# A decoder block on one core: three more gate pairs by seven products, shorter head turns, second buffers for keys and bias

## The chip, the core and the metric

The kernel runs on one core of a Trainium2 chip. The metric is the device time of one execution in microseconds (us); below, TensorE (PE in the rows), DVE (VectorE), ACT (ScalarE), POOL (GpSimd) and SP (SyncE, which issues the DMAs) are the core's engines. Each runs its own instruction list in order and waits on semaphores.

## What is computed

A hybrid decoder block for 1024 tokens of 1024 channels, in float32:

```python
q, k, v, cb, cc, ch, g_conv, g_attn = split(x @ w_in)
y_conv = cb * causal_width3_filter(cc * ch, conv_w)
y_attn = sliding_window_attention(q, k, v, sinks)   # 16 query heads, 4 key heads of 64, window 128, ALiBi
merged = sigmoid(g_conv) * y_conv + sigmoid(g_attn) * y_attn
x = layer_norm(alpha * x + merged @ w_out)
x = layer_norm(alpha * x + (silu(x @ w_gate) * (x @ w_up)) @ w_down)
```

## The kernel before

Every factor of a matrix product is split into a high and a low part (`_hi`, `_lo`, in the fp32r format), and a product is three matmuls per depth tile: high by high, high by low, low by high. ACT writes the high parts with a copy; POOL subtracts to get the low parts of weights (L667 in the head stage, L698 in the pairs, L757 in the output stage), DVE those of activations.

The stages follow each other on TensorE:

1. A prologue: x is transposed, keys and values are projected.
2. The seven-product stage. `CONV_PAIRS` lists pairs of 128-channel tiles, (cc, ch) or (gc, cb) of tile j. `conv_product` multiplies the two tiles of a pair with all 1024 tokens as a 2 x 2 block product with seven instead of eight block products (7 x 4 depth tiles x 3 matmuls of 128x512). POOL's `conv_weights` forms sums and low parts, ACT's `conv_pair_act` high parts and tanh, DVE's `conv_pair` the combined blocks, the filter taps and the gates. Before, there are 12 pairs: (cc, ch) of all eight j, and (gc, cb) of the four even j.
3. The head stage, one turn for each of the four key heads (k). A unit is one weight tile by one half of the tokens: 8 depth tiles (slots), 24 matmuls. `HEAD_TILES` and `UNITS` give the units of a turn: attention gates ga (4 units), for k in `PLAIN` also the (gc, cb) tiles of odd j = 2k + 1 (4 units), and queries q of the next head (4 units). Before, all four k are in `PLAIN`. Each turn also has the attention of its head: 8 token blocks b, one in `STEP[k]` slots (12 with gc and cb, 8 without). `PE_STEPS` puts three pieces of a block between the depth tiles of the units: `scores` at slot 0 of the block (8 matmuls), `turn` (8 transposes of the normalised exponents, L1960) and `values` (4 matmuls, L1973). In the first block of a head each piece has half its size, since there is no block before it.
4. The output stage: 16 units (8 tiles by two halves of the tokens), `project_out`, the first eight with the last attention blocks woven in. In index 9, after two depth tiles, comes `mean(0)`, a matmul on the channel sum of the first half.
5. The feed-forward part and the second normalisation, which the change leaves alone.

What orders the work around the change: for TensorE, ACT, DVE and POOL a list of (slot, step, number), sorted by slot (`PE_STEPS`, `ACT_STEPS`, `DVE_STEPS`, `POOL_STEPS`). The slot is no time: each engine takes its steps in that order and waits in each for what the step needs. `block_at(b, later, later_of_short)` is the start of block b in slots plus an offset, with another offset for turns of 8 units; `unit_end(u)` and `out_end(v)` are the ends of units.

The steps of an attention block b: TensorE scores; DVE `softmax` (scores into `sc` with the bias, L1454, and the minimum, L1457); ACT four `exponents` (L1006); DVE `normalise` (reciprocal L1462, product L1464); TensorE transposes; ACT `probs_high` (`pt_hi`) and DVE `probs_low` (`pt_lo`, L1472); TensorE values; ACT `values_low` (`o_lo`) and DVE `gate_attention` (L1483, L1486). Scores live in one buffer, so scores of block b wait until DVE has taken those of b - 1. At the end of a half head POOL's `merge` adds the gated attention to the convolution.

The next head's preparation: low query copies by DVE (L1432) after each q unit; `value_rows`; `keys` (ACT's high copies, DVE's low parts, L1404); `bias` (four instructions of DVE, L1413, and the sink column). Value rows have two buffers; keys and bias have one, so their steps stand behind the last block of the head before, where they wait for its scores and its softmax:

```python
[(-28 if k == 0 else block_at(NB * k - 1, 4.5), "keys", k) for k in range(NKV)],
[(-27 if k == 0 else block_at(NB * k - 1, 8.5, 7.7), "bias", k) for k in range(NKV)],
```

The scores of the first block of the first head wait for 8 low query copies (`q_lo_s`, two for each q unit). In the output stage DVE's `x_sum` (L1491) makes the sum of the residual x out of its high and low parts, eight tiles for each half, and `out_sum` (L1540) adds a product unit to it; POOL's `channel_sum` (L746) adds the finished tiles up. POOL's list ends with low parts of output weights 8, channel sum 6, weights 9, channel sum 7, weights 10 and so on. SP loads weights v when the low part of weights v - 2 is made.

Of the kernel before, what the change touches and what calls it, by code (L numbers as in the profile page):

```python
# [55 lines left out]
PLAIN = (0, 1, 2, 3)  # L56
# [71 lines left out]
def scheduled(*groups):  # L128
# [7 lines left out]
                  + [(block_at(b, 20, 15), "values", b) for b in BLOCKS])  # L136
# [9 lines left out]
    [(block_at(b, 21.2, 16.1), "values", b) for b in BLOCKS],  # L146
    [(-30 if k == 0 else block_at(NB * k - 1, 1.5), "keys", k) for k in range(NKV)],
    [(-31 if k == 0 else TURN_AT[k] - 30.1, "value_rows", k) for k in range(NKV)],
# [12 lines left out]
    [(block_at(b, 22.2, 17.2), "values", b) for b in BLOCKS],  # L161
    [(-28 if k == 0 else block_at(NB * k - 1, 4.5), "keys", k) for k in range(NKV)],
    [(-27 if k == 0 else block_at(NB * k - 1, 8.5, 7.7), "bias", k) for k in range(NKV)],
    [(-29 if k == 0 else TURN_AT[k] - 29.2, "value_rows", k) for k in range(NKV)],
# [8 lines left out]
    [(LAST_TURN + 115 + 1.6 * m, "x_second", m) for m in range(DT)])  # L173
# [5 lines left out]
    [(block_at(NB * k + 3, 25, 20), "merge_first", k) for k in range(NKV)],  # L179
    [(block_at(NB * k + 7, 25.5, 20.5), "merge_second", k) for k in range(NKV)],  # L180
# [29 lines left out]
def build(nc, x, w_in, conv_w, sinks, w_out, ln1_g, ln1_b, w_gate, w_up, w_down, ln2_g, ln2_b, out):  # L210
    ctx = ExitStack()
    with ctx:  # L212
# [47 lines left out]
        with ExitStack() as st:  # L260
# [9 lines left out]
            sb(st, "under_m_lo", [P, DT * HALF - NB * 2 * HD])  # L270
# [61 lines left out]
        def value_rows(k):  # L332
            return vs if k % 2 else vs_even

# [312 lines left out]
        def _(pool):  # L647
# [122 lines left out]
            out_low_part(8)  # L770
            channel_sum(0, 6)
            out_low_part(9)
# [97 lines left out]
        def _(act):  # L870
# [138 lines left out]
            def keys_high(k):  # L1009
                if k:  # L1010
                    act.wait_ge(scores_s, NB * k)
                else:
                    act.wait_ge(k_copied, 4)
                rows = slice((k % 2) * HD, (k % 2 + 1) * HD)
                for to in range(2):
                    act.activation(ks_hi[to * HD:(to + 1) * HD], kst[rows, k // 2], ACT.Copy).then_inc(prep_act, 1)
# [257 lines left out]
        def _(dve):  # L1274
# [125 lines left out]
            def keys_low(k):  # L1400
                dve.wait_ge(prep_act, 3 * k + 3)
                rows = slice((k % 2) * HD, (k % 2 + 1) * HD)
                for to in range(2):
                    dve.tensor_tensor(ks_lo[to * HD:(to + 1) * HD], kst[rows, k // 2], fp(ks_hi[rows]),  # L1404
                                      ALU.subtract).then_inc(prep_dve, 1)

            def bias_of(k):

                if k:
                    dve.wait_ge(soft_s, SOFT * NB * k)  # L1410
# [768 lines left out]
```

## Time and profile before

| | us |
|---|---|
| median of three runs | 1372.82 |
| lowest and highest run | 1371.51, 1373.48 |
| the profiled execution | 1372.48 |
| its span, first to last instruction | 1370.7 |

| engine | busy us | share of the span | instructions |
|---|---|---|---|
| TensorE, matmuls | 1344.4 | 98% | 6506 |
| DVE | 845.0 | 62% | 1167 |
| ACT | 526.8 | 38% | 973 |
| POOL | 728.1 | 53% | 487 |

The span is what the trace covers; the execution's own time is 1.8 us longer and is what the runs are compared by. Busy time of TensorE is the union of its matmuls, whose ends are modelled: a matmul of 128x512 is drawn 0.38 us long while the next one starts 0.22 us after it. How fast TensorE really goes is read from the count of matmuls in a stretch and from the granted clock (1.00 is full speed).

### The profile page before, as it was taken

The page shows a single profiled execution, that of the slowest core. Times are in us where ns is not written, and L with a number is a line of the kernel's source. Part 1 is how long each engine was busy: PE and PEld are TensorE (multiplying, and loading weights), DVE is VectorE, ACT ScalarE, POOL GpSimd, SP SyncE. Part 2 cuts the span into 40 slices and gives each one's busy share as a digit, 9 for nine tenths or more (in the row PEclk, how much of TensorE's full clock was granted, in tenths as well). Part 3 has the DMA queues.
Part 4 walks back from the last instruction along what each step waited for, and adds up shares of the span by engine and source line. Part 5 has one row for each costly group of instructions (what it writes and reads, how often), then busy time and mean ns, then how long its engine had stood idle before and what let it go on. Part 6 is the DMA issues. An engine that isn't in the chain of part 4 may idle for free. (4 is left out here: it accounts for less than half of the span.)

```text
span 1370.7 us, 18062 instructions
## 1 busy us (share of the span) xinstructions
PE 1344.4 (98%) x6506; PEld 1178.2 (86%) x6506; DVE 845.0 (62%) x1167; ACT 526.8 (38%) x973; POOL 728.1 (53%) x487
## 2 busy tenths in 40 slices
PE   9999999999999999999899999999999999999997
PEld 8888888878888888888688888888888888888886
DVE  5666555555777867897677844645446454464547
ACT  6422322234555655656155332331323313233143
POOL 5588788621222222225784584754747547475474
PEclk9999999999999999999999999999999999999999
DMA  6121112221111111112420131211212112111113
GB/s 185 56 62 56 51 55 62 62 62 32 32 32 47 46 32 31 32 46 78 117 67 31 46 93 33 63 56 56 69 34 63 57 53 69 38 61 59 50 54 123
DMA packets 128816, 80.58 MB, mean 59 GB/s; under 512 B 8816, under 2 KB 123504, under 8 KB 128752
## 3 DMA queue, kind: packets, MB, share of 16 engines
q1 hardware_dynamic: 128752, 79.73, 19.5%
q8 instruction: 39, 0.64, 0.2%
q14 instruction: 25, 0.20, 0.1%
HBM read 75.53 MB, written 4.19 MB: 58 GB/s over the span
## 5 line engine op out<-in xcount | busy, mean ns | idle before, releaser
L816 POOL TENSOR_TENSOR w_lo<-raw,w_hi 128x512 fp32r<-128x512 f32 x80 | 110.2, 1378 | 204.1 <-ACT w_hi L1189 204.1
L667 POOL TENSOR_TENSOR w_lo<-raw,w_hi 128x1024 fp32r<-128x1024 f32 x28 | 70.2, 2507 | 225.1 <-ACT w_hi L875 215.9
L1647 DVE TENSOR_TENSOR res<-res,ps 128x512 f32<-128x512 f32 x128 | 87.1, 686 | 60.1 <-PE ps L1818 60.1
L1816 PE MATMUL ps<-hid_hi,wd_hi 128*128 128x512 f32 x320 | 121.5, 380 | 0.1
L1817 PE MATMUL ps<-hid_lo,wd_hi 128*128 128x512 f32 x320 | 121.3, 379 | 0.0
L1818 PE MATMUL ps<-hid_hi,wd_lo 128*128 128x512 f32 x320 | 121.3, 379 | 0.0
L2109 PE MATMUL ps<-act_hi,w_hi 128*128 128x512 f32 x320 | 121.3, 379 | 0.0
L2110 PE MATMUL ps<-act_lo,w_hi 128*128 128x512 f32 x320 | 121.3, 379 | 0.0
L2111 PE MATMUL ps<-act_hi,w_lo 128*128 128x512 f32 x320 | 121.3, 379 | 0.0
L1816 PE MATMUL ps<-act_hi,w_hi 128*128 128x512 f32 x272 | 104.5, 384 | 0.0
L1817 PE MATMUL ps<-act_lo,w_hi 128*128 128x512 f32 x272 | 103.1, 379 | 0.0
L1818 PE MATMUL ps<-act_hi,w_lo 128*128 128x512 f32 x272 | 103.1, 379 | 0.0
L2109 PE MATMUL ps<-a_hi,w_hi 128*128 128x512 f32 x240 | 91.0, 379 | 0.0
L2110 PE MATMUL ps<-a_lo,w_hi 128*128 128x512 f32 x240 | 91.0, 379 | 0.0
L2111 PE MATMUL ps<-a_hi,w_lo 128*128 128x512 f32 x240 | 91.0, 379 | 0.0
L698 POOL TENSOR_TENSOR w_lo<-raw,w_hi 128x512 fp32r<-128x512 f32 x48 | 68.3, 1424 | 34.3 <-ACT w_hi L910 34.3
L816 POOL TENSOR_TENSOR w_lo<-w_sum,w_hi 128x512 fp32r<-128x512 f32 x60 | 80.8, 1355 | 8.5 <-ACT w_hi L1189 8.3
L1803 PE MATMUL ps<-act_hi,w_hi 128*128 128x512 f32 x208 | 83.5, 401 | 1.3 <-ACT w_hi L916 1.3
L1804 PE MATMUL ps<-act_lo,w_hi 128*128 128x512 f32 x208 | 81.1, 390 | 0.0
L1189 ACT ACTIVATE w_hi<-raw 128x512 fp32r<-128x512 f32 x80 | 49.8, 622 | 71.2 <-POOL raw L828 50.6
L1006 ACT ACTIVATE exps<-sc,neg_m 128x257 f32<-128x257 f32 (+1 forms) x128 | 63.6, 497 | 28.9 <-DVE neg_m L1457 25.8
L1928 PE MATMUL ps<-x_hi,w_hi 128*128 128x512 f32 x192 | 72.8, 379 | 0.0
(254 smaller groups left out, 3599.6 us busy)
## 6 DMA issues: line engine op xcount, KB each, us to landing
raw<-in_w_in SPq DMA_DIRECT2D x28, 512.0 KB, 3.8
raw<-in_w_in SPq DMA_DIRECT2D x48, 256.0 KB, 3.0
raw<-in_w_gate SPq DMA_DIRECT2D x40, 256.0 KB, 2.8
raw<-in_w_up SPq DMA_DIRECT2D x40, 256.0 KB, 3.1
raw_d<-in_w_down SPq DMA_DIRECT2D x20, 512.0 KB, 3.4
raw<-in_w_out SPq DMA_DIRECT2D x16, 512.0 KB, 3.9
xs<-in_x SPq DMA_DIRECT2D x8, 512.0 KB, 6.8
out<-rows SPq DMA_DIRECT2D x7, 512.0 KB, 2.7
```

The source lines that it names most:

```text
L667: pool.tensor_tensor(w_lo[:, slot], raw[:, slot], fp(w_hi[:, slot]), ALU.subtract).then_inc(w_lo_s, 1)
L816: pool.tensor_tensor(wide(ring(w_lo, n)), src, fp(wide(ring(w_hi, n))), ALU.subtract).then_inc(pl_s, 1)
L1647: dve.tensor_tensor(tile, tile, bank, ALU.add).then_inc(add_s, 1)
L1803: pe.matmul(bank, w_h(t), folded(a_hi(t)), start=(t == 0), stop=False)
L1804: pe.matmul(bank, w_h(t), folded(a_lo(t)), start=False, stop=False)
L1816: pe.matmul(bank, w_h(t), hi, start=(t == 0), stop=False)
L1817: pe.matmul(bank, w_h(t), lo, start=False, stop=False)
L1818: last = pe.matmul(bank, w_l(t), hi, start=False, stop=(t == tiles - 1))
L1928: pe.matmul(out, hi, b_hi, start=(t == 0 and not on), stop=False, skip_group_check=True)
L2109: pe.matmul(out, hi, b_hi, start=(t == 0 and not on), stop=False, skip_group_check=True)
L2110: pe.matmul(out, hi, b_lo, start=False, stop=False, skip_group_check=True)
L2111: last = pe.matmul(out, lo, b_hi, start=False, stop=(t == 3), skip_group_check=True)
```

## The change

`PLAIN` shrinks from all four heads to the last one. So (gc, cb) of j = 1, 3 and 5 become pairs of the seven-product stage (15 in place of 12), and the turns of heads 0 to 2 have 8 units and 8 slots a block; the last turn keeps 12. In turns of 8 units, values come 18 slots after their block's scores (7 behind the transposes at 11), the steps that follow them are shifted with them, and on DVE they now stand between the softmax and the normalising of block b + 2. Keys and bias get second buffers, for even heads, in space that is free until the output stage, and their preparation is cut into pieces that are spread over blocks 2 to 6 of the turn before. The first scores wait for 6 low query copies. In the output stage the x sums of the second half go behind the sums of output tiles 6 and 7 on DVE, and POOL makes the low part of output weights 9 ahead of channel sums 6 and 7.

```diff
...
-PLAIN = (0, 1, 2, 3)
+PLAIN = (3,)
 CONV_PAIRS = []
...
 PE_STEPS = sorted([(block_at(b, 0), "scores", b) for b in BLOCKS] + [(block_at(b, 14, 11), "turn", b) for b in BLOCKS]
-                  + [(block_at(b, 20, 15), "values", b) for b in BLOCKS])
+                  + [(block_at(b, 20, 18), "values", b) for b in BLOCKS])
...
     [(block_at(b, 15.2, 12.1), "turn", b) for b in BLOCKS],
-    [(block_at(b, 21.2, 16.1), "values", b) for b in BLOCKS],
-    [(-30 if k == 0 else block_at(NB * k - 1, 1.5), "keys", k) for k in range(NKV)],
-    [(-31 if k == 0 else TURN_AT[k] - 30.1, "value_rows", k) for k in range(NKV)],
+    [(block_at(b, 21.2, 19.1), "values", b) for b in BLOCKS],
+    [(-30 if k == 0 else block_at(NB * k - 6, 8.1), "keys", k) for k in range(NKV)],
+    [(-31 if k == 0 else block_at(NB * k - 7, 8.1), "value_rows", k) for k in range(NKV)],
     [(LAST_TURN + 14 + 4 * m, "mix_first", m) for m in range(6)],
...
     [(block_at(b, 16.2, 13), "turn", b) for b in BLOCKS],
-    [(block_at(b, 22.2, 17.2), "values", b) for b in BLOCKS],
-    [(-28 if k == 0 else block_at(NB * k - 1, 4.5), "keys", k) for k in range(NKV)],
-    [(-27 if k == 0 else block_at(NB * k - 1, 8.5, 7.7), "bias", k) for k in range(NKV)],
-    [(-29 if k == 0 else TURN_AT[k] - 29.2, "value_rows", k) for k in range(NKV)],
+    [(block_at(b, 22.2, 20.2), "values", b) for b in BLOCKS],
+    [(-29 if k == 0 else block_at(NB * k - 6, 4.6, 4.1), "value_rows", k) for k in range(NKV)],
+    [(-28.5 + to / 4 if k == 0 else block_at(NB * k - 5 + to, 4.6, 4.1), f"keys{to}", k) for k in range(NKV)
+     for to in range(2)],
+    [(-27.5 + g / 4 if k == 0 else block_at(NB * k - 3 + g, 4.6, 4.1), f"bias{g}", k) for k in range(NKV)
+     for g in range(2)],
+    [(-27 if k == 0 else block_at(NB * k - 1, 8.5, 7.7), "sink", k) for k in range(NKV)],
     [(LAST_TURN + 14.8 + 4 * m, "mix_first", m) for m in range(6)],
...
     [(LAST_TURN + 113.2 + 0.1 * (m - 6), "mix_second", m) for m in (6, 7)],
-    [(LAST_TURN + 115 + 1.6 * m, "x_second", m) for m in range(DT)])
+    [(out_end(DT - 2) + 0.4, "x_second", 0)],
+    [(out_end(DT - 1) + 0.4 + 0.1 * m, "x_second", m) for m in range(1, DT)])
...
     [(unit_end(last_unit(len(HEAD_TILES) - 2 + v)) + 1.5, "out_weight", v) for v in range(2)],
-    [(block_at(NB * k + 3, 25, 20), "merge_first", k) for k in range(NKV)],
-    [(block_at(NB * k + 7, 25.5, 20.5), "merge_second", k) for k in range(NKV)],
+    [(block_at(NB * k + 3, 25, 23), "merge_first", k) for k in range(NKV)],
+    [(block_at(NB * k + 7, 25.5, 23.5), "merge_second", k) for k in range(NKV)],
     [(out_end(v - 2) + 1.5, "out_weight", v) for v in range(2, DT)],
...
             vs_even = sb(st, "vs_even", [P, NB, 2 * HD], F32R)
-            sb(st, "under_m_lo", [P, DT * HALF - NB * 2 * HD])
+            ks_hi_even = sb(st, "ks_hi_even", [P, S], F32R)
+            ks_lo_even = sb(st, "ks_lo_even", [P, S], F32R)
+            bias_even = sb(st, "bias_even", [P, G, 2 * P])
             q_st = sb(st, "q_st", [P, G, S], F32R)
...
             return vs if k % 2 else vs_even
+
+        def keys_of(k):
+            return (ks_hi, ks_lo) if k % 2 else (ks_hi_even, ks_lo_even)
+
+        def bias_of(k):
+            return bias if k % 2 else bias_even
...
             out_low_part(8)
+            out_low_part(9)
             channel_sum(0, 6)
-            out_low_part(9)
             channel_sum(0, 7)
...
             def keys_high(k):
-                if k:
-                    act.wait_ge(scores_s, NB * k)
-                else:
+                if k == 0:
                     act.wait_ge(k_copied, 4)
+                if k > 1:
+                    act.wait_ge(scores_s, NB * (k - 1))
                 rows = slice((k % 2) * HD, (k % 2 + 1) * HD)
                 for to in range(2):
-                    act.activation(ks_hi[to * HD:(to + 1) * HD], kst[rows, k // 2], ACT.Copy).then_inc(prep_act, 1)
+                    act.activation(keys_of(k)[0][to * HD:(to + 1) * HD], kst[rows, k // 2], ACT.Copy).then_inc(prep_act, 1)
...
-            def keys_low(k):
+            def keys_low(k, to):
                 dve.wait_ge(prep_act, 3 * k + 3)
                 rows = slice((k % 2) * HD, (k % 2 + 1) * HD)
-                for to in range(2):
-                    dve.tensor_tensor(ks_lo[to * HD:(to + 1) * HD], kst[rows, k // 2], fp(ks_hi[rows]),
-                                      ALU.subtract).then_inc(prep_dve, 1)
-
-            def bias_of(k):
-
-                if k:
-                    dve.wait_ge(soft_s, SOFT * NB * k)
-                for g in range(G):
-                    slope = float(np.float32(2.0 ** (-8.0 * (G * k + g + 1) / NQ)))
-                    dve.scalar_tensor_tensor(out=bias[:, g], in0=negdist[:], scalar=slope, in1=mask[:],
-                                             op0=ALU.mult, op1=ALU.add).then_inc(prep_dve, 1)
+                hi, lo = keys_of(k)
+                dve.tensor_tensor(lo[to * HD:(to + 1) * HD], kst[rows, k // 2], fp(hi[rows]),
+                                  ALU.subtract).then_inc(prep_dve, 1)
+
+            def fill_bias(k, g):
+
+                if k > 1:
+                    dve.wait_ge(soft_s, SOFT * NB * (k - 1))
+                slope = float(np.float32(2.0 ** (-8.0 * (G * k + g + 1) / NQ)))
+                dve.scalar_tensor_tensor(out=bias_of(k)[:, g], in0=negdist[:], scalar=slope, in1=mask[:],
+                                         op0=ALU.mult, op1=ALU.add).then_inc(prep_dve, 1)
+
+            def sink_column(k):
                 dve.tensor_scalar(sc[:, :, 2 * P:], snk[:, G * k:G * (k + 1)].rearrange("p (g o) -> p g o", o=1), -1.0,
...
                 dve.scalar_tensor_tensor(out=sc[:, :, lo:2 * P], in0=scores_ps[:, :, lo:], scalar=-SCALE,
-                                         in1=bias[:, :, lo:], op0=ALU.mult, op1=ALU.subtract).then_inc(soft_s, 1)
+                                         in1=bias_of(b // NB)[:, :, lo:], op0=ALU.mult,
+                                         op1=ALU.subtract).then_inc(soft_s, 1)
                 soft_done(b, 1)
...
                     gate_attention(n)
-                elif step == "keys":
-                    keys_low(n)
-                elif step == "bias":
-                    bias_of(n)
+                elif step in ("keys0", "keys1"):
+                    keys_low(n, int(step[4]))
+                elif step in ("bias0", "bias1"):
+                    for g in range(2):
+                        fill_bias(n, 2 * int(step[4]) + g)
+                elif step == "sink":
+                    sink_column(n)
                 elif step == "value_rows":
...
                     pe.wait_ge(prep_dve, 8 * k + 3)
-                    pe.wait_ge(q_lo_s, 8 * k + (4 if k else 8))
+                    pe.wait_ge(q_lo_s, 8 * k + (4 if k else 6))
                 if n == 4:
...
                 keys = slice(max(n - 1, 0) * P, (n + 1) * P)
+                k_hi, k_lo = keys_of(k)
                 for g in range(G):
                     dst = scores_ps[:, g, (P if n == 0 else 0):]
-                    pe.matmul(dst, q_st[:, g, blk(n)], ks_hi[:, keys], start=True, stop=False)
-                    last = pe.matmul(dst, q_st[:, g, blk(n)], ks_lo[:, keys], start=False, stop=True)
+                    pe.matmul(dst, q_st[:, g, blk(n)], k_hi[:, keys], start=True, stop=False)
+                    last = pe.matmul(dst, q_st[:, g, blk(n)], k_lo[:, keys], start=False, stop=True)
                 last.then_inc(scores_s, 1)
...
```

## Rows read from the trace of the kernel before

**Rows 1.** The page, busy time by engine.

```profile
PE 1344.4 (98%) x6506; PEld 1178.2 (86%) x6506; DVE 845.0 (62%) x1167; ACT 526.8 (38%) x973; POOL 728.1 (53%) x487
```

**Rows 2.** Windows (start:end, length; busy by engine; then granted clock, DMA).

```profile
57.30:275.80 218.50, 218.50 (x1014) 191.33 (x1013) 121.52 (x145) 62.91 (x104) 172.91 (x129) 1.00 0.20 58
299.40:306.20 6.80, 6.25 (x19) 5.37 (x20) 2.47 (x5) 2.02 (x9) 2.35 (x1) 0.50 0.26 77
395.00:398.40 3.40, 3.40 (x11) 2.77 (x10) 1.53 (x4) 0.50 (x1) 1.40 (x1) 0.50 0.00 0
478.00:563.50 85.50, 83.05 (x444) 73.77 (x443) 63.65 (x92) 47.85 (x110) 19.80 (x8) 1.00 0.13 38
674.80:681.70 6.90, 6.20 (x13) 4.30 (x14) 0.00 (x0) 1.06 (x1) 5.48 (x4) 0.51 0.46 133
```

**Rows 3.** Timeline at the first scores (start, length, instruction, [idle before it]).

```profile
293.22 1.41 DVE L1432 TENSOR_TENSOR q_st<-ps,q_st 64x512 fp32r<-64x512 f32 x2 [3.04 <-ACT q_st L989]
298.40 1.41 DVE L1432 TENSOR_TENSOR q_st<-ps,q_st 64x512 fp32r<-64x512 f32 x2 [3.77 <-ACT q_st L989]
299.95 0.45 PE L1949 MATMUL ps<-ks_hi,q_st 128*128 128x128 f32 x1 [2.83 <-DVE q_st L1432]
```

**Rows 4.** TensorE's waits: total us, times, longest.

```profile
PE ps L1973 <- DVE pt_lo L1472: 7.4, 3, 2.5
```

**Rows 5.** Timeline of the output stage, POOL, DVE, ACT, TensorE.

```profile
660.99 1.66 POOL L746 TENSOR_TENSOR acc<-acc,res 128x512 f32<-128x512 f32 x1 [1.83 <-DVE res L1540]
669.64 3.46 POOL L746 TENSOR_TENSOR acc<-acc,res 128x512 f32<-128x512 f32 x1 [4.23 <-DVE res L1540]
673.07 2.33 POOL L757 TENSOR_TENSOR w_lo<-raw,w_hi 128x1024 fp32r<-128x1024 f32 x1
...
663.12 5.85 DVE L1491 TENSOR_TENSOR res<-act_hi,act_lo 128x512 f32<-128x512 f32 x6
669.49 2.48 DVE L1491 TENSOR_TENSOR res<-act_hi,act_lo 128x512 f32<-128x512 f32 x4
...
665.08 1.06 ACT L1072 ACTIVATE w_hi<-raw 128x1024 fp32r<-128x1024 f32 x1 [4.10 <-PE ps L1807]
...
675.50 0.77 PE L1816 MATMUL ps<-m_hi,w_hi 128*128 128x512 f32 x1 [4.56 <-issue]
```

**Rows 6.** DVE by line, third turn: count | busy us, mean ns | idle before.

```profile
L1472 DVE TENSOR_TENSOR pt_lo<-ps,pt_hi 128x512 fp32r<-128x512 f32 x15 | 9.6, 680 | 0.0
L1464 DVE TENSOR_TENSOR exps<-exps,rden 128x1024 f32<-128x1024 f32 x7 | 9.0, 1283 | 0.2
L1457 DVE TENSOR_REDUCE neg_m<-sc 128x4 f32<-128x1028 f32 x7 | 8.6, 1224 | 0.2
L1454 DVE SCALAR_TENSOR_TENSOR sc<-ps,bias 128x1024 f32<-128x1024 f32 x7 | 8.5, 1221 | 2.8 <-PE ps L1950 2.8
L1483 DVE TENSOR_TENSOR o_sum<-ps,o_lo 64x256 f32<-64x256 f32 x16 | 7.2, 453 | 2.2 <-ACT o_lo L1036 1.9
L1486 DVE SCALAR_TENSOR_TENSOR tga<-tga,o_sum 128x256 f32<-128x256 f32 x8 | 5.6, 706 | 0.3
L1432 DVE TENSOR_TENSOR q_st<-ps,q_st 64x512 fp32r<-64x512 f32 x8 | 5.5, 689 | 0.2
L1404 DVE TENSOR_TENSOR ks_lo<-kst,ks_hi 64x1024 fp32r<-64x1024 f32 x2 | 2.4, 1222 | 0.1
L1413 DVE SCALAR_TENSOR_TENSOR bias<-negdist,mask 128x256 f32<-128x256 f32 x4 | 1.4, 418 | 0.0
L1462 DVE RECIPROCAL rden<-rsum 128x4 f32<-128x4 f32 x8 | 1.4, 177 | 10.8 <-ACT exps L1006 10.8
L1437 DVE SCALAR_TENSOR_TENSOR res<-tgc,res 128x512 f32<-128x512 f32 x2 | 1.4, 692 | 1.5 <-ACT tgc L998 1.5
L1443 DVE TENSOR_TENSOR res<-ps,res 128x512 f32<-128x512 f32 x2 | 1.4, 682 | 0.0
```

## The prediction, made before the changed kernel was run

> **What bounds the kernel now.** I read the page first: TensorE is busy 98% of the span [rows 1], so time can go only where TensorE has fewer matmuls, waits less, or runs at its higher clock. Then the stages by windows [rows 2]. In the seven-product stage TensorE never stops: 218.5 us for 1014 instructions, 0.2155 us each at clock 1.00, while POOL works 172.9 us of it, DVE 121.5 and ACT 62.9; each has room. A 12-unit head turn (the third, 478.0 to 563.5) holds 83.05 us of TensorE work, and DVE is busy 63.65 us of 85.5. Three stretches run at clock 0.50, the lower of the two levels (1.2 of 2.4 GHz). Each begins during or soon after a TensorE wait: 2.83 us ahead of the first scores [rows 3], one of three waits of about 2.5 us for `pt_lo` at turn ends [rows 4], and 4.56 us in the output stage [rows 5]. The other two waits for `pt_lo` left no slow stretch (the third turn's window shows 1.00), so a gap near 2.5 us may or may not lower the clock, and a longer one did.
>
> The profiled execution took 1372.48 us (span 1370.7), 0.34 under the median of the three runs, 1372.82. I sum against 1372.48.
>
> **Three gates into pairs.** Three (gate, b) tile pairs leave the head turns, 4 units of 24 matmuls each, and become seven-product pairs of 84 matmuls. TensorE loses 3 x (96 - 84) = 36 matmuls: 36 x 0.2155 = **7.8 us gained**. A pair takes 84 x 0.2155 = 18.1 us; beside it lie on average 14.4 us of POOL, 10.1 of DVE and 5.2 of ACT ([rows 2] divided by 12 pairs). TensorE shows no wait over those 12, and a new pair has the neighbours that the old gate pairs have, so I cost the other engines at nothing; if POOL's cover went, a pair would cost what POOL exceeds 18.1 us by. The bytes loaded stay the same: four loads of 256 KB in place of two of 512 KB.
>
> **First scores.** The wait for eight low query copies becomes one for six. The sixth ends at 293.22 + 1.41 = 294.6, the eighth at 299.8 [rows 3]; TensorE arrives at 297.1. The 2.83 us go, and with them the slow stretch, in which 6.25 us of TensorE work [rows 2] took twice its time: 3.1 us. **5.9 us gained.** What is late next is softmax 0 on DVE, behind the eighth copy until 299.8; its transposes now lie 11 slots behind the scores, and half a block of softmax is done before.
>
> **Turn ends.** Here values of the last block wait for `pt_lo`, which on DVE stands behind the next head's bias, gate work and query copies. With second buffers keys and bias are spread over blocks 3 to 6, and values of the last block come 18 slots behind its scores, when `pt_lo` is already behind it on DVE. 7.4 us of waits [rows 4] and half of 3.40 us at clock 0.50 [rows 2] go: **9.1 us gained**. What these waits become is the next step.
>
> **Eight-unit turns.** Without gate units TensorE has 83.05 - 96 x 0.2155 = 62.4 us per turn, 7.8 a block. DVE has 63.65 less its four gate instructions (2 x 692 + 2 x 682 ns, 2.75 us) [rows 2, 6] = 60.9 us, so the two nearly tie and the place of the work decides. A full block costs DVE, by the means [rows 6], 1.22 (scores) + 1.22 (minimum) + 0.18 + 1.28 (normalising) + 2 x 0.68 (`pt_lo`) + 2 x 0.45 + 0.71 (gate) = 6.9 us. Query copies add 1.38 in blocks 5, 6, 7 and the next 0; keys 1.22 in blocks 3 and 4; bias 0.84 in 5 and 6. Over TensorE's 7.8 that is 0.3 + 0.3 + 1.3 + 1.3 + 0.6 (with the sink column) = 3.8 us. I add 0.95 where POOL's merge of the first half, which falls into block 5, holds up the normalising product of two SBUF operands. The slack: transposes are 11 slots behind scores, 11 x 3 x 0.2155 = 7.1 us, plus the next block's scores, two blocks' values and one block's transposes, 3.5 us of attention on TensorE ((62.4 - 192 x 0.2155) / 8 = 2.6 a block, and 0.9 more for values), 10.6; less 6.9, less 0.4 because a query copy waits for its unit and ACT: 3.3. So 3.8 + 0.95 - 3.3, about 1.4 us of waits a turn; the half block 0 and blocks 1 and 2 work the rest off. **3 x 1.4 = 4.2 us lost**, in gaps under 1 us, too short to lower the clock by the two gaps above that did not. The ends: nothing, if all fits, and no gain, since TensorE's work is already counted; and, if DVE's present idle time before the reciprocal (10.8 us a turn [rows 6]) stays whole, 60.9 + 10.8 - 62.4 = 9.3 a turn, 28 in all. I take a value near the lower end: gate work, 8 x 1.6 = 12.9 us a turn, is now ordered before the reciprocal and fills that idle time. ACT (47.85 us a turn [rows 2]) loses two gate activations and two weight splits.
>
> **Output stage.** TensorE's ninth unit (index 8) ends at 675.50 - 4.56 = 670.9; index 9 waits to 675.50 for its low weights, which POOL makes at 673.07, behind the channel sum of tile 6, which waited for DVE behind six x sums [rows 5]. In the new order POOL starts them when ACT's high part is there (665.08 + 1.06). DVE's first two x sums hold the port until about 666.6, so 666.6 to 668.9 for weights 9: in time. But now channel sums 6 and 7 stand behind them, and TensorE's mean, two steps into index 9 (670.9 + 1.3 = 672.2), waits for channel sum 7. DVE's x sum 8 waits for POOL to 668.9 and runs to 669.5; POOL does channel sum 6 to 670.7 while DVE adds output tile 7 out of PSUM; then DVE has seven x sums in a row, 7 x 0.62 = 4.3 us. The rows at 669.49 and 669.64 show four of them running through while POOL waits: its sum lasts 3.46 us and ends 1.13 us after the last of them. So channel sum 7 ends near 670.7 + 4.3 + 1.1 = 676.1, and TensorE waits 3.9 us where it waited 4.56, then runs slowly as now (6.20 us of work in the slow stretch [rows 2], 3.1 us). **0.7 us gained.** Ends: nothing or a loss of 1 if the slow stretch is longer; 7.7 (4.56 + 3.1) if the sums get through. The weights of index 10 and 11 come after channel sum 7 (678.4 and 680.8), before TensorE needs them.
>
> The Trainium skill (SBUF — State Buffer, section "Who interferes with whom") says that a DVE instruction with two SBUF inputs and a GpSimd instruction that reads SBUF exclude each other, and that the order of issue decides which one blocks. By that rule channel sum 7 would go ahead of the third x sum, and the sum would end at 1346.6. The row at 669.64 speaks against it, the row at 660.99 for it.
>
> **Sum.** 7.8 + 5.9 + 9.1 - 4.2 + 0.7 = 19.3; 1372.5 - 19.3 = **1353.2 us**.
>
> **Rivals.** *A: the output gap closes whole.* After one x sum POOL gets its turn, as it did at 660.99 between two `m_lo` instructions (1.66 us: a wait of about 0.4, then its work). Channel sum 7 then ends near 672.5, TensorE waits 0.3 us, the clock holds, and 6.6 us more go: 1346.6. Against it: the four x sums at 669.49 are the very instruction. 30%. *B: the short turns wait more.* If locks with POOL or late ACT parts cost another 2 to 4 us a turn, or one gap there lowers the clock (1.7 to 3.1 us), the time is 1357 to 1366. For it: DVE would be busy 98% of a turn; against it: 10.8 us of its waits have something to fill them. 15%. *C: slower.* The exponent chain stays serial: each block pays DVE's 6.9 us, its extra work and ACT's exponents unfilled. The turn becomes 60.9 + 10.8, and with the waits for `o_lo` (1.9 [rows 6]) 73.6 us, 11.2 over TensorE's 62.4, 33.6 in three turns against 23.5 gained elsewhere: 1382.6. It decides from 7.8 us of waits a turn, about 1 us in every block. 4%. *D: one of the removed waits hides another of its size* (the first scores behind keys or bias, say), 1366 to 1373. 3%. My forecast has 48%, and its own range is 1349 to 1357.
>
> **How the numbers follow.** The forecast, A with small waits in the turns (down to 1343), and most of B give 1343 to 1362. C and the worst of B lie above; A without any wait in the turns lies below. A measurement of this kernel tells 0.2%, 2.7 us, from no change. Faster 0.94, within it 0.02, slower 0.04.
>
> **What would show it.** Right: 6470 TensorE instructions; 15 pairs of 18.1 us; no wait before the first scores and clock 1.00 there; no `pt_lo` wait; short turns of 63 to 65 us with small waits of the transposes (L1960) for the normalised exponents near blocks 6 and 7; a wait at the mean matmul in the output stage, with a long POOL channel sum beside DVE's x sums. Wrong: waits in most blocks of the short turns, or new stretches at clock 0.50 there; a conv stage in which TensorE waits for POOL; no wait at the mean.

## The result, and the profile after

The changed kernel takes **1363.94 us** (median of 4 runs, 1362.72 to 1365.03); the kernel before took 1372.57 beside it. The ratio is 0.9937, 95% interval 0.992 to 0.9954. The gain is 8.6 us where 19.3 were forecast, and the time lies above the range. The profiled run took 1363.65 us, its span 1361.9, that of before 1370.7 [rows 1]: the sums below are made against these 8.8 us.

First the page's busy time by engine, then TensorE's waits (in total, times, longest), then windows: the pair stage; three stretches of a short turn's length, each begun in the middle of a turn (the last reaches into the 12-unit turn); and the slow stretch of the output stage (columns as in [rows 2]).

```profile
PE 1337.0 (98%) x6470; PEld 1167.1 (86%) x6470; DVE 875.7 (64%) x1185; ACT 534.6 (39%) x991; POOL 751.8 (55%) x514
```

```profile
PE ps L1978 <- DVE exps L1478: 6.6, 6, 1.9
PE ps L2031 <- DVE sq_acc L1514: 2.9, 1, 2.9
PE ps L1991 <- DVE pt_lo L1486: 2.3, 8, 0.5
...
PE ps L1820 <- ACT w_hi L887: 1.3, 1, 1.3
```

```profile
57.30:330.00 272.70, 272.70 (x1265) 238.66 (x1264) 147.81 (x177) 79.50 (x133) 212.51 (x161) 1.00 0.20 58
...
383.90:450.20 66.30, 63.55 (x347) 55.00 (x347) 63.37 (x88) 44.45 (x106) 13.91 (x7) 1.00 0.11 32
450.20:517.10 66.90, 63.64 (x347) 54.99 (x347) 63.90 (x88) 44.68 (x106) 14.53 (x7) 1.00 0.11 32
517.10:584.00 66.90, 64.17 (x347) 55.43 (x346) 59.87 (x89) 42.87 (x101) 16.14 (x7) 1.00 0.11 32
...
680.30:690.50 10.20, 9.38 (x30) 8.23 (x31) 2.05 (x4) 4.88 (x6) 9.55 (x6) 0.50 0.35 103
```

What is there to see: 6470 instructions, 36 fewer. 15 pairs in 272.70 us, 18.2 each, without a wait. The wait for `q_st` [rows 3] and the three of 2.5 us for `pt_lo` [rows 4] are gone, and so are their two slow stretches. New are short waits of the transposes for the normalised exponents (L1978) and of values for `pt_lo` (L1991), one of 1.3 us for the high part of a head weight at the end of the pair stage, and one of 2.9 us at the variance (L2031) with 10.20 us at clock 0.50 behind it, in place of 4.56 and 6.90 [rows 5, 2]. From the start of the ninth output unit to the second half's mean the kernel before takes 56.33 us (665.51 to 721.84) and the changed one 56.38 (656.70 to 713.08): the output stage is worth nothing. So, by the sum, the span's 8.8 us are 7.8 (pairs) + 5.9 (first scores) + 9.1 (turn ends) - 1.46 (the wait for the head weight: TensorE's next matmul starts 1.68 us behind the last in place of 0.22) + 0 - x, and x, what the three short turns lose, is **12.5 us**, where 4.2 were forecast. The list of waits shows 8.9 of it (6.6 + 2.3). It counts from the modelled end of a matmul, 0.16 us after the next one could have started, as with the head weight (1.30 listed, 1.46 lost), so it says too little where stops are many and short.

Where it is lost stands in the timeline of the first short turn, DVE first, POOL behind it (start, length, instruction, idle time before):

```profile
372.94 1.23 DVE L1478 TENSOR_TENSOR exps<-exps,rden 128x1024 f32<-128x1024 f32 x1
...
376.81 3.28 DVE L1416 TENSOR_TENSOR ks_lo<-kst,ks_hi 64x1024 fp32r<-64x1024 f32 x1
...
382.82 3.00 DVE L1478 TENSOR_TENSOR exps<-exps,rden 128x1024 f32<-128x1024 f32 x1
...
400.95 2.21 DVE L1478 TENSOR_TENSOR exps<-exps,rden 128x1024 f32<-128x1024 f32 x1
...
376.64 2.37 POOL L679 TENSOR_TENSOR w_lo<-raw,w_hi 128x1024 fp32r<-128x1024 f32 x1 [19.09 <-ACT w_hi L887]
382.39 2.35 POOL L679 TENSOR_TENSOR w_lo<-raw,w_hi 128x1024 fp32r<-128x1024 f32 x1 [3.38 <-ACT w_hi L887]
```

The key copy starts 0.17 us behind a weight's low part and lasts 3.28 us in place of 1.22; its end, 380.09, is the low part's end (379.01) plus about its own 1.22. The exponent product at 382.82 lasts 3.00 beside the next low part, and the one at 400.95, beside POOL's merge, 2.21, in place of 1.22. That is 2.06 + 1.78 + 0.99 = 4.8 us in this turn on an engine that is busy 63.37 of 66.30 us. A fourth meeting, with the merge of the second half, falls into the turn behind: the product at 431.40 lasts 2.02. All of them in the three turns add 16.2 us to DVE. Such a meeting, in which one engine's instruction ends about its own length behind the other's end, is called a lock here. A lock as such isn't a loss of TensorE, only what DVE's slack doesn't cover. **Theory L**: these locks between DVE and POOL are what the short turns lose. **Rivals**: DVE has too much to do in a short turn, whoever runs beside it; or POOL's presence, not its reads, slows it.

### The profile page after: what moved, and what is told of

The parts are those of the page before. It is cut to its first block and busy times, and to the rows that moved or that the text cites. A ratio compares the mean times of both kernels' runs of the same rounds, so it can differ in the third digit from the quotient of the medians.

```text
span 1361.9 us, 18089 instructions
## 1 busy us (share of the span) xinstructions
PE 1337.0 (98%) x6470; PEld 1167.1 (86%) x6470; DVE 875.7 (64%) x1185; ACT 534.6 (39%) x991; POOL 751.8 (55%) x514
## 5 line engine op out<-in xcount | busy, mean ns | idle before, releaser
L828 POOL TENSOR_TENSOR w_lo<-raw,w_hi 128x512 fp32r<-128x512 f32 x80 | 110.3, 1380 | 203.5 <-ACT w_hi L1201 203.5
L679 POOL TENSOR_TENSOR w_lo<-raw,w_hi 128x1024 fp32r<-128x1024 f32 x22 | 53.9, 2449 | 155.5 <-ACT w_hi L887 146.6
L2127 PE MATMUL ps<-act_hi,w_hi 128*128 128x512 f32 x320 | 121.3, 379 | 0.0
L2128 PE MATMUL ps<-act_lo,w_hi 128*128 128x512 f32 x320 | 121.3, 379 | 0.0
L2129 PE MATMUL ps<-act_hi,w_lo 128*128 128x512 f32 x320 | 121.3, 379 | 0.0
L710 POOL TENSOR_TENSOR w_lo<-raw,w_hi 128x512 fp32r<-128x512 f32 x60 | 83.6, 1395 | 42.0 <-ACT w_hi L922 42.0
L1945 PE MATMUL ps<-x_hi,w_hi 128*128 128x512 f32 x240 | 91.0, 379 | 0.0
L1946 PE MATMUL ps<-x_lo,w_hi 128*128 128x512 f32 x240 | 91.0, 379 | 0.0
L1947 PE MATMUL ps<-x_hi,w_lo 128*128 128x512 f32 x240 | 91.0, 379 | 0.0
L1833 PE MATMUL ps<-act_hi,w_hi 128*128 128x512 f32 x224 | 86.6, 387 | 0.0
L1834 PE MATMUL ps<-act_lo,w_hi 128*128 128x512 f32 x224 | 84.9, 379 | 0.0
L1835 PE MATMUL ps<-act_hi,w_lo 128*128 128x512 f32 x224 | 84.9, 379 | 0.0
```

Of the source, the lines that this page charges most:

```text
L710: pool.tensor_tensor(wide(ring(w_lo, n)), src, fp(wide(ring(w_hi, n))), ALU.subtract).then_inc(c_pl, 1)
L828: pool.tensor_tensor(wide(ring(w_lo, n)), src, fp(wide(ring(w_hi, n))), ALU.subtract).then_inc(pl_s, 1)
L1833: pe.matmul(bank, w_h(t), hi, start=(t == 0), stop=False)
L1834: pe.matmul(bank, w_h(t), lo, start=False, stop=False)
L1835: last = pe.matmul(bank, w_l(t), hi, start=False, stop=(t == tiles - 1))
L1945: pe.matmul(out, hi, b_hi, start=(t == 0 and not on), stop=False, skip_group_check=True)
```

## The experiments

All times are medians. Each was run beside the kernel before on its chip: 1373.72 there for experiments 1, 4, the first of 5 and the first of 7; 1372.89 for 2, 6 and the spread x sums of 7; 1372.13 for 3, the second of 5 and the last of 7. A ratio is to that time.

**1. POOL's work behind DVE's normalising product.** One more wait each for the low parts of head weights and for the merges of the short turns (all but the last), until the normalising product of the nearest block is done, so that they lie beside DVE's scores and minimum out of other memory.

```diff
-            def low_part(count, slot):
+            def low_part(count, slot, block=None):
                 pool.wait_ge(w_hi_s, count)
+                if block is not None:
+                    pool.wait_ge(soft_s, SOFT * block + SOFT)
...
+                if STEP[k] == 8 and (k, h) != (NKV - 2, 1):
+                    pool.wait_ge(soft_s, SOFT * (NB * k + (5, 9)[h]) + SOFT)
...
-                    low_part(PRO_TILES + n + 1, n % 2)
+                    at = unit_end(last_unit(n - 2)) if n >= 2 else -1
+                    low_part(PRO_TILES + n + 1, n % 2, at // 8 if 0 < at <= TURN_AT[NKV - 1] else None)
```

> The changed kernel, with POOL's weight low parts and merges of the 8-unit turns made to wait until DVE has normalised the exponents of the block they fall into, so that they run beside DVE's query copies, scores and minimum, which read PSUM or one SBUF operand. Nothing else differs. Theory L (port locks): in the changed kernel the low keys took 3.28 us at 376.81 in place of 1.22 and the normalising products 3.00 at 382.82 and 2.21 at 400.95 in place of 1.22, 4.8 us a turn, and this is what made the turn waits 12 us instead of my 4.2. Then those three go back to about 1.25 us, the transposes' waits for exponents (6.6 us) and the values' waits for pt_lo (2.3 us) fall below 3 us together, and the time is 1353 to 1357. Theory S (DVE has too much work from block 3 on, whoever holds the port): the waits move but stay, 1360 to 1364. Theory D (the later low parts come too late for TensorE): new waits for w_lo in the turns, over 1364.

Measured: **1350.94 us** (1350.09 to 1351.53), ratio 0.9834 (0.9818 to 0.9851), 13.0 below the changed kernel and below the 1353 to 1357 expected. Its timeline of the same stretch, and a window of a short turn's length:

```profile
377.71 1.22 DVE L1421 TENSOR_TENSOR ks_lo<-kst,ks_hi 64x1024 fp32r<-64x1024 f32 x1
...
381.83 1.22 DVE L1483 TENSOR_TENSOR exps<-exps,rden 128x1024 f32<-128x1024 f32 x1
383.19 1.23 DVE L1472 SCALAR_TENSOR_TENSOR sc<-ps,bias_even 128x1024 f32<-128x1024 f32 x1
...
383.20 2.38 POOL L681 TENSOR_TENSOR w_lo<-raw,w_hi 128x1024 fp32r<-128x1024 f32 x1 [24.75 <-DVE exps L1483]
```

```profile
417.70:480.50 62.80, 62.80 (x351) 56.40 (x350) 58.99 (x89) 45.24 (x108) 15.08 (x7) 1.00 0.12 34
```

Both products are back at 1.22, the low part lies beside instructions that take one operand out of PSUM, and TensorE doesn't stop in the turn. DVE does the same instructions as in the changed kernel, so it was not short of time. The start of the first scores and of those of the last turn, in the changed kernel and here, give the loss without the sum above:

```profile
352.61 0.23 PE L1967 MATMUL ps<-ks_hi_even,q_st 128*128 128x128 f32 x1
...
549.18 0.23 PE L1967 MATMUL ps<-ks_hi,q_st 128*128 128x128 f32 x1
```

```profile
353.51 0.23 PE L1972 MATMUL ps<-ks_hi_even,q_st 128*128 128x128 f32 x1
...
537.11 0.23 PE L1972 MATMUL ps<-ks_hi,q_st 128*128 128x128 f32 x1
```

Three short turns take 196.6 us there and 183.6 here, 13.0 less. The slow stretch of the output stage was also shorter, 6.8 us in place of 10.2 behind the same wait of 2.9 us; from the ninth output unit to the end of the span that makes 1.3 us (703.9 in place of 705.2). The first scores start 0.9 later, and the two spans differ by 13.6.

**2. Low parts without reads.** From the third head tile on POOL's subtraction is replaced by a memset, which leaves out these low parts; order and waits are unchanged.

```diff
-                pool.tensor_tensor(w_lo[:, slot], raw[:, slot], fp(w_hi[:, slot]), ALU.subtract).then_inc(w_lo_s, 1)
+                if count > PRO_TILES + 2:
+                    pool.memset(fp(w_lo[:, slot]), 0.0).then_inc(w_lo_s, 1)
+                else:
+                    pool.tensor_tensor(w_lo[:, slot], raw[:, slot], fp(w_hi[:, slot]), ALU.subtract).then_inc(w_lo_s, 1)
```

> The changed kernel with POOL's low parts of the head weights, from the third head tile on, replaced by a memset of the same tile: it leaves out those low parts (they become zero), and POOL then reads nothing from SBUF for them; order and waits are unchanged. Theory L (the low parts and the merge exclude DVE's instructions that read two SBUF operands): the 3.28 us ks_lo and the 3.00 us exponent product go back to about 1.2, the merge's lock stays (1.0 us a turn), waits of the short turns fall from 12.5 to 2 to 4 us in all: 1353.5 to 1356. Rival M (it is not what POOL reads but that POOL runs there at all, its writes, or DVE's own lack of slack): DVE's rows stay long and the time is 1361 to 1364.

Measured: **1351.75 us** (1351.01 to 1351.98), ratio 0.9843 (0.9827 to 0.9859). The same instructions as above, and then, with POOL's merge of the first half, the product that it meets:

```profile
377.12 1.22 DVE L1419 TENSOR_TENSOR ks_lo<-kst,ks_hi 64x1024 fp32r<-64x1024 f32 x1
...
381.23 1.22 DVE L1481 TENSOR_TENSOR exps<-exps,rden 128x1024 f32<-128x1024 f32 x1
...
397.68 2.23 DVE L1481 TENSOR_TENSOR exps<-exps,rden 128x1024 f32<-128x1024 f32 x1
...
376.92 0.95 POOL L680 MEMSET w_lo<- 128x1024 f32 x1 [20.52 <-ACT w_hi L890]
...
396.44 2.38 POOL L744 TENSOR_TENSOR res<-res,tga 128x1024 f32<-128x1024 f32 x1 [12.82 <-DVE tga L1503]
```

POOL writes the same tile at the same place, and the key copy that starts 0.20 us behind it is not held up. It could also be argued that a memset is merely shorter (0.95 for 2.37), but 0.75 us of it still lie beside the key copy, which shows none of them. The merge, which reads SBUF, still holds up the product in the same run, 2.23 us in place of 1.22. So it is POOL's reads. The list of waits has 0.5 us left in the turns, but the three of them take 185.8 us (352.90 to 538.70), 2.2 more than in experiment 1: what the merges' locks are left to cost, within the 2 to 4 that were expected. The time is below the 1353.5 to 1356 expected, and here too the output stage gives 1.3 of it. The Trainium skill (SBUF — State Buffer, section "Who interferes with whom") says just this: two SBUF inputs on DVE exclude a GpSimd instruction that reads SBUF, and not one that only writes it. Both runs agree.

**3. The three gates back in the turns.** One number, all else of the change kept.

```diff
-PLAIN = (3,)
+PLAIN = (0, 1, 2, 3)
```

> The changed kernel with the three gate tile pairs back in the head turns (12 pairs and 12-unit turns as before), all else of the change kept. Theory L (the eight-unit turns lose 12.5 us and the first head weight 1.5, the pairs gain 7.8): 1363.9 + 7.8 - 12.5 - 1.5 = 1357.7, range 1356 to 1360, so this part of the change is a loss by itself. Rival of the prediction's step (7.8 gained, 4.2 lost): 1367.5. Rival E (waits at turn ends come back in 12-unit turns, so that they were what the short turns show): 1363 to 1367, with waits for the low part of the transposed exponents at turn ends.

Measured: **1355.38 us** (1355.31 to 1359.46), ratio 0.989 (0.9854 to 0.9927), 8.6 below the changed kernel and just below the 1356 to 1360 expected, with 12 pairs as before. A stretch of the third turn, to be held against that of [rows 2]:

```profile
464.00:550.00 86.00, 86.00 (x459) 76.69 (x458) 64.18 (x96) 50.14 (x118) 20.89 (x9) 1.00 0.13 38
```

TensorE doesn't stop in a 12-unit turn, and no wait for `pt_lo` is left. By the sum 1361.9 + 7.8 - 12.5 - 1.46 the span should be 1355.7, and 1354.4 with an output stage 1.3 shorter here too; it was 1353.5. So the part of the change that moved the gates lost about 7 us of span by itself (8.4 less those 1.3), and the second buffers with the later values and the early first scores gave all of the gain. With experiment 1's waits the pairs do pay: 1350.94 against 1355.38.

**4. The first head weight in halves.** With 105 products in the pair stage the last one lies in the slot of the first head weight's tile; ACT makes this weight's high part only behind it. Here it makes tiles 4 to 7 three products earlier, and TensorE's first unit begins with these.

```diff
+                if t == 0:
...
+                    act.wait_ge(c_prod, 7 * NCP - 3)
+                    act.activation(w_hi[:, 0, 4:8], raw[:, 0, 4:8], ACT.Copy).then_inc(w_first_s, 1)
+                    act.wait_ge(c_prod, 7 * NCP)
+                    act.activation(w_hi[:, 0, 0:4], raw[:, 0, 0:4], ACT.Copy).then_inc(w_hi_s, 1)
+                    return
...
+                        if n == 4:
+                            pe.wait_ge(w_hi_s, count)
```

> The changed kernel, with the high part of the first head weight written in two halves: depth tiles 4 to 7 as soon as the fourth last seven-product block is done, tiles 0 to 3 after the last; the first query unit takes its depth tiles in that order. Theory R: with 15 pairs the last of 105 products lies in the ring slot of the first head weight (with 12 pairs it lay in the other), so ACT's copy could begin only after the last product, and TensorE waited 1.3 us (330.14). Then that wait goes, and the time falls by about 1.4 us, to 1361.5 to 1363.5. Rival: ACT is late for another reason (it is busy with the last pair), and the wait stays at 1 us or more.

Measured: 1361.87 us (1361.45 to 1364.13), ratio 0.9917 (0.9901 to 0.9934). The 1.3 us for `w_hi` (L887) are gone from TensorE's waits, 0.3 for the low part (L679) are new: 1.0 gained. The rest of the 2.1 is no more than the output stage differs by: its slow stretch is 6.8 us here, and the stage 1.3 us shorter.

**5. First scores, from both sides.** In the changed kernel eight low query copies again (the diff); in the kernel before, on the same line, six in place of eight.

```diff
-                    pe.wait_ge(q_lo_s, 8 * k + (4 if k else 6))
+                    pe.wait_ge(q_lo_s, 8 * k + (4 if k else 8))
```

> The changed kernel, with the first scores waiting for eight low query copies again: one part undone. Theory of the prediction: the wait of about 2.8 us ahead of the first scores comes back, and where the clock falls with it up to 3.1 us more: 1366.5 to 1370. Rival D of the prediction (the removed wait only gave way to another of its size, in the turns): the time stays within 1.5 us of the changed kernel, 1362.5 to 1365.5, because the first turn starts with less lag on DVE.

> The kernel before with one number changed: the first scores wait for six low query copies in place of eight. The prediction's step: 2.8 us of wait and 3.1 us of slow clock go, 1372.6 - 5.9 = 1366.7, range 1365.5 to 1368; the first scores start without a wait and the stretch at clock 0.50 behind them is gone. Rival (something else holds the scores of the short first block, as softmax 0 comes no earlier): a wait of 1 to 3 us at the first transposes and 1369 to 1372.

Measured: 1368.81 us (1365.96 to 1369.82; ratio 0.9956, 0.9941 to 0.9971) for the first, 4.9 above the changed kernel, and 1366.55 (1364.54 to 1368.42; 0.9962, 0.9945 to 0.9979) for the second, 5.6 below the kernel before on its chip. The wait, and the clock behind it, in the first (TensorE's waits, then the window), and the stretch of the first scores in the second:

```profile
PE ps L1967 <- DVE q_st L1445: 2.8, 1, 2.8
```

```profile
357.80:361.20 3.40, 3.40 (x10) 2.65 (x9) 1.19 (x4) 1.98 (x8) 0.18 (x1) 0.50 0.52 154
```

```profile
293.00:306.00 13.00, 13.00 (x66) 11.50 (x65) 4.46 (x8) 5.77 (x14) 3.15 (x2) 1.00 0.18 53
```

Wait and slow stretch come and go with this one number: 2.83 and half of 3.4 to 6.8 us. Nothing behind the scores takes their place. That 5.6 lies so near to 5.9 is in part luck: in the second's profiled run the slow stretch at a turn end is gone too, though the three waits for `pt_lo` are all there, and a wait that neither main kernel's profiled run has stands in the pair stage:

```profile
PE ps L1973 <- DVE pt_lo L1472: 7.4, 3, 2.5
...
PE ps L1928 <- DVE cu_st L1356: 1.8, 1, 1.8
```

**6. The old order of the output stage** in the changed kernel: DVE's eight x sums and POOL's channel sum 6 where they were before.

```diff
-    [(out_end(DT - 2) + 0.4, "x_second", 0)],
-    [(out_end(DT - 1) + 0.4 + 0.1 * m, "x_second", m) for m in range(1, DT)])
+    [(LAST_TURN + 115 + 1.6 * m, "x_second", m) for m in range(DT)])
...
+            channel_sum(0, 6)
             out_low_part(9)
-            channel_sum(0, 6)
```

> The changed kernel with the output stage's order of before: DVE's eight second x sums at their old place, POOL's channel sum 6 ahead of the low part of weight 9. Reading Z (the stage is worth nothing: 56.4 us from the ninth unit to the second mean in both kernels, the wait for weight 9 became a wait at the variance): 1363.9 within 1.5. Rival (the prediction's step: 0.7 us gained, with a lower end of 1 lost and an upper of 7.7): 1364.6 at its value, up to 1371 if the new order removes the gap whole and something else hid it. In the trace Reading Z expects again a wait of 4 to 5 us for the low part of weight 9 and none at the variance.

Measured: 1364.47 us (1361.34 to 1366.95), ratio 0.9941 (0.9918 to 0.9964). The order is worth nothing that can be told. In the profiled run TensorE waits 3.2 us for index 9's low weights again and not at the variance, where 4 to 5 were expected for the weights; only 3.5 us, begun in that wait, run at clock 0.51.

**7. The x sums at other places**, three ways: 2 to 7 behind the centring; one or two behind each output tile, with the inverse one tile earlier; the same with the last x sum and the last output sum earlier. The last was tried with experiments 1 and 4 in it, the second both alone and with them.

```diff
...
                     centre(0)
+                    for m in range(2, DT):
+                        x_sum(1, m)
...
-                if v == DT + 3:
+                if v == DT + 2:
                     invert(0)
+                for m in {DT: (2, 3), DT + 1: (4,), DT + 2: (5,), DT + 3: (6,)}.get(v, ()):
+                    x_sum(1, m)
...
                     normalise_half(0, range(4))
+                    x_sum(1, 7)
...
-DT + 3: (6,)
+DT + 3: (6, 7)
-                    normalise_half(0, range(4, DT), 6, lambda: out_sum(OUT_TILES - 2))
+                    normalise_half(0, range(4, DT), 6, last_sums)
```

> The changed kernel, with DVE's x sums 2 to 7 of the second half put behind the centring of the first half (two remain ahead, for the next two output tiles). Theory X: in the changed kernel seven x sums took 10.2 us, turn about with POOL, so the sums of output tiles 8 and 9 ended at 672.4 and not about 669, the centring and the squares came 3.3 us late, and TensorE waited 2.9 us for the squares and then ran 10.2 us at clock 0.50. Then the wait at the variance is under 0.5 us, no slow stretch follows it, and the time falls by 2.9 + about 4.7 us to 1355 to 1358. Rival Y: the squares on ACT, POOL and DVE are the chain that ends last, whatever stands ahead of the centring: the wait stays over 2 us and the time within 2 us of the changed kernel, 1362 to 1366.

> The changed kernel with only the x sums 2 to 7 spread, one or two behind each output tile. Theory S: the wait of 2.9 us at the variance and the 10.2 us at clock 0.50 (4.7 us lost) go: 1363.9 - 7.6 = 1356.3, range 1355 to 1358. Rival T: the wait moves to a later instruction of the same stage and the clock falls all the same: 1362 to 1366.

> The changed kernel with three edits together: POOL's low parts and merges behind the normalising product (1350.9 by itself), the first head weight's high part in halves (2 us less by itself), and the x sums 2 to 7 of the output stage spread, one or two behind each output tile that DVE adds, in place of seven in a row before the centring. Theory S (the variance comes late because seven x sums in a row, 10.2 us beside POOL, stand ahead of the centring; spread, each finds DVE idle beside TensorE's next tile): the 2.9 us wait at the variance goes and with it the slow stretch that still costs 3.4 us after the first edit, so 1350.9 - 2 - 6.3 = 1342.6, range 1340 to 1345. Rival T (the port is the limit of that stage: x sums cost 1.3 to 1.9 us each beside POOL wherever they stand, so the wait moves on to the inverse or the second scale, as it did when they stood behind the centring): the edits of head stage and first weight alone, 1347 to 1350, with a wait of 3 to 7 us later in the output stage.

> The kernel of the three edits together, with its last x sum ahead of the normalisation of the first half (it stood in it, and the last output sum behind all of it, so that the second mean waited 4.5 us for the last channel sum and the clock fell to 0.50 for 6.8 us), and the last output sum directly behind the one before it. Theory S (the places decide: spread x sums fit if none of them stands ahead of something that TensorE reads next): no wait over 1 us in the output stage and clock 1.00 there, so 1349.1 - 4.5 - 3.4 + 1 = 1342, range 1340.5 to 1345. Rival T (the port between DVE and POOL is full in this stage, and the wait only moves): 1347 to 1351, with one wait of 3 to 7 us and a slow stretch at another line.

Measured: behind the centring 1366.19 us (1365.61 to 1367.02; ratio 0.9942, 0.9926 to 0.9959); spread, alone, 1364.46 (1363.06 to 1365.83; 0.9934, 0.9917 to 0.9951); spread, with 1 and 4, **1349.08** (1348.87 to 1350.08; 0.9826, 0.9812 to 0.9839); with the last sums earlier, 1350.43 (1346.67 to 1350.82; 0.9834, 0.9803 to 0.9865). TensorE's longest wait in the output stage of each, in this order:

```profile
PE ps L2041 <- DVE inv L1527: 7.1, 1, 7.1
```

```profile
PE ps L2026 <- POOL acc L758: 4.6, 1, 4.6
```

```profile
PE ps L2052 <- POOL acc L762: 4.5, 1, 4.5
```

```profile
PE ps L2063 <- POOL sq_acc L769: 2.1, 1, 2.1
```

Four misses. The wait at the variance goes each time, and one at a later line takes its place: the inverse, the second mean's channel sum, the second variance; each brings a stretch of 6.8 us or more at clock 0.50. That is against my Theories X and S, which gave 1342 to 1358; the times fall near their rivals', which put the cause in the port of DVE and POOL. Whether that port or the order is the limit is not shown. From the ninth output unit to the end of the span the profiled runs take 707.4 us with the x sums behind the centring, 705.2 and 705.1 spread, 703.2 with the last sums earlier, and 702.7 in the old order of experiment 6, against 705.2 in both main kernels; so by its one profiled run the last place gained about 2 us. What 1349.08 has over 1350.94 is no more than the first head weight gives. It is the best median found, 14.9 us below the changed kernel; 1350.43 can't be told from it, nor can 1350.94 (in the profiled run of 1350.43, 1.8 us went to a wait for `cu_st` in the pair stage, which that of the 1349.08 kernel does not have; the lowest of its five runs is 1346.67).

## Why the prediction was wrong, point by point

- **Three gates into pairs**, 7.8 us: right for the pairs (36 matmuls fewer, 18.2 us a pair, no wait in 272.70 us). Wrong where I costed the other engines at nothing: the 105th product takes a slot that the first head weight needs, 1.46 us lost.
- **First scores**, 5.9: right; 4.9 and 5.6 in experiment 5.
- **Turn ends**, 9.1: right as far as shown. The waits and their slow stretch are gone; experiment 3 is 16.8 below before on its chip, and 5.9 + 9.1 + 1.3 that its output stage takes less (703.9 us to the end of the span in place of 705.2) are 16.3. 1.7 of the 9.1 is the slow stretch at one turn end, which in experiment 5 was gone with the waits still there.
- **Eight-unit turns**, 4.2 forecast, 12.5 measured: **the step that failed.** I added "0.95 where POOL's merge of the first half [...] holds up the normalising product" and stopped there. The merge's lock measured 0.99, and that of the second half's merge, which I left out, 0.80. But two low parts of head weights a turn do the same to a key copy and another product, 2.06 and 1.78 us, and they stand in the same POOL queue: a cost that my sum left out. With these two my own terms would have been 3.8 + 0.95 + 3.84 - 3.3 = 5.3 a turn, 15.9 in three, nearer to 12.5 than 4.2. Without any lock they give 0.5 a turn, and experiment 1's turn shows none. So the surplus and the slack were about right (a turn of experiment 1 takes 62.2 us, from 412.9 to 475.1, where I had 62.4 for TensorE alone); what was missing is the count of POOL's instructions that meet a DVE instruction with two SBUF operands. In the 12-unit turns before, the means of these lines [rows 6] were 1222 and 1283 ns: hardly a lock there, and I took that for a price instead of a coincidence of places. This is rival B: locks with POOL, 8.3 us more than forecast or 2.8 a turn (I gave it 2 to 4), and a time within its 1357 to 1366. I held it for a 15% case, and the range, up to 1362, cut its upper part off. A short turn took 66.6 us (416.0 to 482.6) where I had looked for 63 to 65.
- **Output stage**, 0.7 forecast, 0 measured: right in size by a wrong mechanism. The mean did not wait (0.1 us), which I had named as a sign of being wrong: POOL got its channel sums in between x sums, as rival A had it. The rule on the order of issue that the prediction cites from the Trainium skill (SBUF — State Buffer, section "Who interferes with whom") would have it so too. But A's 6.6 us did not come either, because the x sums paid: seven of them take 10.21 us in place of 4.3, and the centring behind them starts at 672.38, so that TensorE waits at the variance. DVE, POOL, TensorE of the changed kernel:

```profile
661.05 10.21 DVE L1505 TENSOR_TENSOR res<-act_hi,act_lo 128x512 f32<-128x512 f32 x7
...
672.38 3.66 DVE L1519 TENSOR_TENSOR res<-res,ps 128x512 f32<-128x512 f32 x6
...
659.92 3.43 POOL L758 TENSOR_TENSOR acc<-acc,res 128x512 f32<-128x512 f32 x2
663.31 5.59 POOL L769 TENSOR_TENSOR wd_lo<-raw,wd_hi 128x1024 fp32r<-128x1024 f32 x2
...
681.12 1.20 PE L2031 MATMUL ps<-mean_of,sq_acc 128*128 128x1 f32 x5 [2.93 <-DVE sq_acc L1514]
```

A lock has two sides: I made one x sum wait for POOL and let the other seven run through.

## What to carry to other kernels

Where a stage is shortened until two engines nearly tie, list every instruction of DVE with two SBUF operands and every POOL instruction that reads SBUF in it, and price each meeting at what is left of the other's run; a mean from a stage with slack is no price for one without. POOL's work that isn't urgent can be tied behind such an instruction, so that it lies beside DVE's reads of PSUM: that was worth 13 us here, more than the change itself. Price the loss from the start of one block of work to the next: the list of waits showed 8.9 us of 13. Look where a removed wait's work goes: in the output stage each new order only named another line.

## What the runs showed of the hardware that was not expected

The same two instructions met in both ways. In the kernel before four x sums ran through in 2.48 us while POOL's channel sum, started 0.15 us behind the first, took 3.46 [rows 5]. In experiment 6, with the old order, the same two started 0.16 us apart, and they alternated:

```profile
661.87 5.71 DVE L1504 TENSOR_TENSOR res<-act_hi,act_lo 128x512 f32<-128x512 f32 x4
...
662.03 1.65 POOL L757 TENSOR_TENSOR acc<-acc,res 128x512 f32<-128x512 f32 x1 [4.24 <-DVE res L1553]
663.65 2.79 POOL L768 TENSOR_TENSOR w_lo<-raw,w_hi 128x1024 fp32r<-128x1024 f32 x1
```

What decides between them stays open. So does the length of a slow stretch: behind the same wait of 2.9 us at the variance the granted clock stayed at 0.50 for 10.20 us in the changed kernel and the first run of experiment 5, and for 6.8 to 6.9 us in experiments 1 to 4; the output stage then differs by 1.3 us. It varies between executions of one kernel as well: the four of the changed kernel have mean granted clocks of 0.995, 0.996, 0.998 and 0.997 at 1363.65, 1362.72, 1364.23 and 1365.03 us, and the time doesn't follow the clock. Nor is the length of a wait enough to tell whether the clock falls: behind 2.54 us at a turn end it fell in the kernel before and did not in the second kernel of experiment 5, and behind 2.1 us in the output stage, in the last run of experiment 7, it fell. No run here sets either at will.
